# Leaving the normalized residual unscaled until the next stage adds to it

**Trace summary.** One profiled execution on the slowest core, in us unless ns is written; L12 is line 12 of the kernel. 1 busy time (PEld: TensorE's weight loads), 2 busy tenths in 40 slices (PEclk: granted clock), 3 DMA queues, 4 the chain that ended last, 5 costly groups with the idle time before them and its releaser, 6 DMA issues.

```text
span 3217.1 us, 47892 instructions; the slowest of 8 cores (3190.9 to 3217.1 us)
## 1 busy us (share of the span) xinstructions
PE 2965.0 (92%) x16416; PEld 1382.1 (43%) x16416; DVE 1500.9 (47%) x2556; ACT 1102.3 (34%) x1684; POOL 395.5 (12%) x521
## 2 busy tenths in 40 slices
PE   5998989889998999878999999999999999988997
PEld 2444444434443444333444444444444444434453
DVE  0226465673345236745432354664443245675633
ACT  0213434352223225444321232433322125446432
POOL 1001111100000003223000010100000001314200
PEclk8999999989998789989999999999999999989998
DMA  9775366759899877768874734334344443423351
GB/s 196 184 178 131 99 187 180 190 152 227 225 237 216 233 177 192 188 160 205 217 230 154 224 125 139 110 99 131 132 132 139 143 138 121 148 96 120 117 178 63
DMA packets 173193, 523.86 MB, mean 163 GB/s; under 512 B 19744, under 2 KB 24736, under 8 KB 172704
## 3 DMA queue, kind: packets, MB, share of 16 engines
q1 hardware_dynamic: 106112, 353.80, 32.7%
q0 software_dynamic: 32032, 99.89, 20.0%
q10 hardware_dynamic: 34816, 67.12, 6.6%
HBM read 480.42 MB, written 140.20 MB: 193 GB/s over the span
## 4 chain that ended last, share of the span: by engine, by line
PE 70%; DMA 13%; DVE 7%; issue 5%; ACT 3%; POOL 1%; ACTq 0%; DVEq 0%; another core or an unknown queue 0%; SPq 0%; POOLq 0%
PE ps L782 69%; DMA ret_s<-s_regC 7%; DVE s_xa L1386 3%; DMA wbf<-s_wb 3%; DMA s_xb<-xT 1%; DMA s_regC<-sret 1%; ACT s_reg L1149 1%; ACT L1149 1%; ACT s_regC L1149 1%; DVE s_reg L1389 1%; DVE s_reg L1650 1%; PE ps L786 0%; DVE s_fp L1386 0%; ACT s_xb L1149 0%; DVE s_regC L1389 0%
## 5 line engine op out<-in xcount | busy, mean ns | idle before, releaser
L782 PE MATMUL ps<-s_xb,s_wb 128*128 128x512 bf16 x7296 | 1687.0, 389 | 98.5 <-DMA s_xb<-xT 21.5
L782 PEld LDWEIGHTS ps<-s_xb,s_wb 128*128 128x128 bf16 x7296 | 718.5, 100 | 990.4 <-issue 235.9
L782 PE MATMUL ps<-s_reg,s_wb 128*128 128x512 bf16 x3856 | 885.1, 387 | 39.3 <-DVE s_regC L1389 13.6
L1386 DVE TENSOR_TENSOR s_reg<-ps,s_reg 128x512 bf16<-128x512 f32 x352 | 242.0, 690 | 1031.9 <-PE ps L782 775.2
L1149 ACT ACTIVATE s_reg<-ps 128x512 bf16<-128x512 f32 x520 | 302.6, 595 | 933.9 <-PE ps L782 895.0
L782 PEld LDWEIGHTS ps<-s_reg,s_wb 128*128 128x128 bf16 x3856 | 377.6, 99 | 502.0 <-issue 94.8
L1149 ACT ACTIVATE s_xb<-s_xa 128x512 bf16<-128x512 f32 x192 | 120.5, 629 | 530.7 <-DVE s_xa L1389 424.4
L1718 POOL DMA_DIRECT2D s_wb<-wts x185 | 99.3, 540 | 1234.9 <-PE ps L782 903.1
L1149 ACT ACT_TABLE_LOAD x133 | 170.6, 1283 | 76.9 <-PE ps L782 70.5
L1389 DVE SCALAR_TENSOR_TENSOR s_xa<-ps,s_xa 128x512 f32<-128x512 f32 x128 | 88.0, 687 | 213.2 <-PE ps L782 213.0
L1149 ACT ACTIVATE s_xb<-s_xa,s_ptab 128x512 bf16<-128x512 f32 x160 | 118.7, 805 | 88.1 <-DVE s_xa L1386 88.1
(11 more groups left out here) (108 smaller groups left out, 1628.0 us busy)
## 6 DMA issues: line engine op xcount, KB each, us to landing
s_wb<-wbf SPq DMA_DIRECT2D x433, 512.0 KB, 3.5
s_wb<-wts POOLq DMA_DIRECT2D x177, 512.0 KB, 8.5
wbf<-s_wb SPq DMA_DIRECT2D x177, 512.0 KB, 6.9
s_regC<-sret ACTq DMA_DIRECT2D x64, 512.0 KB, 6.1
ret_s<-s_regC ACTq DMA_DIRECT2D x64, 512.0 KB, 7.8
s_xa<-xT SPq DMA_DIRECT2D x16, 512.0 KB, 10.7
yT<-s_xa SPq DMA_DIRECT2D x16, 512.0 KB, 6.2
s_wb<-wbf SPq DMA_DIRECT2D x12, 416.0 KB, 3.8
```

The costliest lines, as they stand in the source:

```text
L782: return e.matmul(out, lhs, rhs, start=start, stop=stop)
L1386: return e.tensor_tensor(out=out, in0=x, in1=y, op=op)
```

**Starting point.**

| | us |
|---|---|
| median of 3 runs | 3199.74 (3196.71 to 3206.11) |
| the profiled execution's own time | 3218.7 |
| its span, core 5 (the slowest of 8, which span 3190.9 to 3217.1) | 3217.1 |
| TensorE matmul busy (PE) | 2965.0 (92%) |
| VectorE busy (DVE) | 1500.9 (47%) |
| ScalarE busy (ACT) | 1102.3 (34%) |
| GpSimd busy (POOL) | 395.5 (12%) |
| granted TensorE clock, core 5 | 0.956 of full speed |

**Computes.**

```python
for layer in range(DEPTH):                       # DEPTH = 2, D_MODEL = 1024, ALPHA = sqrt(2)
    x = layer_norm(ALPHA * x + 0.5 * swiglu(x, ffn1_w_in[layer], ffn1_w_out[layer]), ln_g[layer, 0], ln_b[layer, 0])
    if layer % 2 == 0: m = retention_mixer(x, ...)   # 4 heads, rotary, chunkwise state
    else:              m = rglru_mixer(x, ...)       # conv of 4, gates, linear recurrence
    x = layer_norm(ALPHA * x + m, ln_g[layer, 1], ln_b[layer, 1])
    x = layer_norm(ALPHA * x + 0.5 * swiglu(x, ffn2_w_in[layer], ffn2_w_out[layer]), ln_g[layer, 2], ln_b[layer, 2])

def layer_norm(x, g, b):
    mu = mean(x); var = mean(square(x - mu))
    return (x - mu) * rsqrt(var + LN_EPS) * g + b
```

**Change tried.**

`xa` keeps the bare normalized value. The units `lk` and `xscale` are gone. The gain times ALPHA becomes the per-partition scalar of the addition of the stage's first output block sum; the offset times ALPHA is never added to `xa` before the mean is subtracted: the squares take it as a bias, the first sum takes the sum of the eight offsets, and the subtraction of the mean adds it. FFN stages work on twice the value (factor 2 instead of the 0.5 on the matmul result), with four times the epsilon.

```diff
-            if not final:
-                for q in range(8):
-                    o.at(ln_at + 21.4 + 2.0 * q, ("lk", g, k, c, q))
...
-                    ts(pder[:, 0:96], ptab[:, 0:96], ALPHA, None, MUL, None).then_inc(*CON.tick("pder"))
+                    for part in (0, 48):
+                        for k in range(5):
+                            o = part + 8 * k
+                            ts(pder[:, o:o + 8], ptab[:, o:o + 8], ALPHA * sum_scale(k + 1), None, MUL, None).then_inc(*CON.tick(("pder", part, k)))
+                    w.wait_ge(CON, ("pder", 48, 4))
+                    e.tensor_reduce(out=pder[:, 106:111], in_=pder[:, 48:88].rearrange("p (k n) -> p k n", k=5), axis=mybir.AxisListType.X,
+                                    op=ADD).then_inc(*CON.tick("pder"))
...
-                elif kind == "xscale":
-                    g, c = a
-                    w.wait_ge(XAL[c], (g, 3))
-                    for kc in range(KC):
-                        ts(xa[c][:, kc, :], xa[c][:, kc, :], ALPHA, None, MUL, None).then_inc(*XAR.tick((g, 0, c, kc)))
...
-                            act(xb[c][:, oc, :], xa[c][:, oc, :], AF.Square).then_inc(*SQ.tick((g, k, c, oc)))
+                            if k == 0:
+                                act(xb[c][:, oc, :], xa[c][:, oc, :], AF.Square).then_inc(*SQ.tick((g, k, c, oc)))
+                            else:
+                                act(xb[c][:, oc, :], xa[c][:, oc, :], AF.Square, bias=PD(48 + (k - 1) * 8 + oc)).then_inc(*SQ.tick((g, k, c, oc)))
...
+                        src = ps(("out", g, k, c, hd, oc))[:, :]
+                        x = xa[c][:, oc, :]
+                        if hd > 0:
+                            w.wait_ge(Z, (g, k, c, hd - 1, oc))
+                            i = tt(x, src, x, ADD)
+                        elif k == 0:
+                            w.wait_ge(XAL[c], (g, 3))
+                            i = stt(x, x, 2.0 * ALPHA, src, MUL, ADD)
                         else:
-                            w.wait_ge(Z, (g, k, c, hd - 1, oc))
-                        src = ps(("out", g, k, c, hd, oc))[:, :]
-                        if k in FFN_STAGES:
-                            i = stt(xa[c][:, oc, :], src, 0.5, xa[c][:, oc, :], MUL, ADD)
-                        else:
-                            i = tt(xa[c][:, oc, :], src, xa[c][:, oc, :], ADD)
+                            w.wait_ge(CON, "pder")
+                            w.wait_ge(XBR, (g, k, c, oc))
+                            i = stt(x, x, PD((k - 1) * 8 + oc), src, MUL, ADD)
...
-                            tt(lsum[c][:], xa[c][:, 0, :] if oc == 1 else lsum[c][:], xa[c][:, oc, :], ADD).then_inc(*SUM.tick((g, k, c, oc)))
+                                i = tt(lsum[c][:], lsum[c][:], x, ADD)
+                            elif k == 0:
+                                i = tt(lsum[c][:], xa[c][:, 0, :], x, ADD)
+                            else:
+                                i = stt(lsum[c][:], xa[c][:, 0, :], PD(106 + k - 1), x, ADD, ADD)
+                            i.then_inc(*SUM.tick((g, k, c, oc)))
...
-                        tt(xa[c][:, kc, :], xa[c][:, kc, :], mean[:, :], SUB).then_inc(*SUB_.tick((g, k, c, kc)))
+                        if k == 0:
+                            i = tt(xa[c][:, kc, :], xa[c][:, kc, :], mean[:, :], SUB)
+                        else:
+                            i = stt(xa[c][:, kc, :], xa[c][:, kc, :], PD(48 + (k - 1) * 8 + kc), mean[:, :], ADD, SUB)
+                        i.then_inc(*SUB_.tick((g, k, c, kc)))
...
-                elif kind == "lk":
-                    g, k, c, kc = a
-                    w.wait_ge(XBR, (g, k + 1, c, kc))
-                    w.wait_ge(CON, "pder")
-                    ts(xa[c][:, kc, :], xa[c][:, kc, :], PD(k * 8 + kc), PD(48 + k * 8 + kc), MUL, ADD).then_inc(*XAR.tick((g, k + 1, c, kc)))
```

More of the change, by code:

```diff
@@ L65 @@
 CT_LAY, CT_W = _layout([("ksc", 16), ("kdec", 16), ("geps", 16), ("triS", SC), ("kscS", 4), ("kdecS", 4),
-                        ("gepsS", 4 * SC), ("rowmask", SB), ("lneps", 1), ("quarter", 1), ("one", 1)])
+                        ("gepsS", 4 * SC), ("rowmask", SB), ("lneps", 1), ("lneps4", 1), ("quarter", 1), ("one", 1)])
 PT_LAY, PT_W = _layout([("ln_g", 48), ("ln_b", 48), ("gn_g", 16), ("conv_w", 40), ("conv_b", 10),
@@ L97, in build_ctab @@
     put("lneps", LN_EPS)
+    put("lneps4", 4.0 * LN_EPS)
     put("quarter", 0.25)
@@ L444, in schedule @@
             o.units += [("xa", 0, 1), ("xaS",)]
-        if kind == "up" and k == 0 and arg == 12:
-            o.units += [("xscale", g, c)] + ([("xscaleS",)] if c == 1 and g == 0 else [])
+        if kind == "up" and k == 0 and g == 0 and c == 1 and arg == 12:
+            o.units.append(("xscaleS",))
         if kind == "out" and k == 0 and c == 0 and arg == 0:
@@ L473, in schedule @@
                 o.at(ln_at + 13.4, ("lbS", k))
-            if not final:
-                for q in range(8):
-                    o.at(ln_at + 21.4 + 2.0 * q, ("lk", g, k, c, q))
-            elif g + 1 < NG:
+            if final and g + 1 < NG:
                 o.at(ln_at + 3.4, ("xb", g + 1, c))
@@ L512, in done_in, with sum_scale @@
     return [oc for oc in range(KC) if n * 16 < (oc + 1) * nk <= (n + 1) * 16]
+def sum_scale(k):
+    return 2.0 if k in FFN_STAGES else 1.0
 SCHED, USES = schedule()
@@ L599, in build_once @@
         ptab = sb("ptab", [128, PT_W], F32)
-        pder = sb("pder", [128, 96 + 10], F32)
+        pder = sb("pder", [128, 96 + 10 + 6], F32)
         pdh = sb("pdh", [128, 20], F32)
@@ L1211, in scalar @@
                     w.wait_ge(LNV, (g, k, c))
-                    act(lvar[:, 0:wid], lvar[:, 0:wid], AF.Ln, bias=CT("lneps"), scale=1.0).then_inc(*LNL.tick((g, k, c)))
+                    act(lvar[:, 0:wid], lvar[:, 0:wid], AF.Ln, bias=CT("lneps4" if k in FFN_STAGES else "lneps"), scale=1.0).then_inc(*LNL.tick((g, k, c)))
                     w.wait_ge(LNL, (g, k, c))
@@ L1409, in vector @@
                     ts(PD(96, 106), PD(96, 106), -0.5 * LRU_C, None, MUL, None).then_inc(*CON.tick("cl"))
-                elif kind == "xscale":
-                    g, c = a
-                    w.wait_ge(XAL[c], (g, 3))
-                    for kc in range(KC):
-                        ts(xa[c][:, kc, :], xa[c][:, kc, :], ALPHA, None, MUL, None).then_inc(*XAR.tick((g, 0, c, kc)))
                 elif kind == "xscaleS":
                     w.wait_ge(XALS, 0)
-                    ts(xaS[:], xaS[:], ALPHA, None, MUL, None).then_inc(*XAR.tick("S"))
+                    ts(xaS[:], xaS[:], 2.0 * ALPHA, None, MUL, None).then_inc(*XAR.tick("S"))
                 elif kind == "up":
@@ L1436, in vector @@
                         w.wait_ge(OUT, (g, k, c, hd, oc))
-                        if hd == 0:
-                            w.wait_ge(XAR, (g, k, c, oc))
-                        else:
-                            w.wait_ge(Z, (g, k, c, hd - 1, oc))
-                        src = ps(("out", g, k, c, hd, oc))[:, :]
-                        if k in FFN_STAGES:
-                            i = stt(xa[c][:, oc, :], src, 0.5, xa[c][:, oc, :], MUL, ADD)
-                        else:
-                            i = tt(xa[c][:, oc, :], src, xa[c][:, oc, :], ADD)
+                        src = ps(("out", g, k, c, hd, oc))[:, :]
[6 more added lines that the diff above has]
+                            i = stt(x, x, 2.0 * ALPHA, src, MUL, ADD)
+                        else:
+                            w.wait_ge(CON, "pder")
+                            w.wait_ge(XBR, (g, k, c, oc))
+                            i = stt(x, x, PD((k - 1) * 8 + oc), src, MUL, ADD)
                         i.then_inc(*Z.tick((g, k, c, hd, oc)))
@@ L1464, in vector @@
                         pv = b[:, 0:KC * SC].rearrange("p (k n) -> p k n", k=KC)
[L1465 to L1469, removed]
+                        tt(xaS[:], pv, xaS[:], ADD).then_inc(*ZS.tick((k, hd)))
                         if kind == "outS" or hd == HEADS - 1:
@@ L1757, in gpsimd @@
                         w.wait_ge(LPS, (k, "z"))
-                        e.tensor_scalar(out=xaS[:], in0=xaS[:], scalar1=ALPHA, scalar2=None, op0=MUL).then_inc(*LPS.tick((k, "xa")))
+                        e.tensor_scalar(out=xaS[:], in0=xaS[:], scalar1=ALPHA * sum_scale(k + 1), scalar2=None, op0=MUL).then_inc(*LPS.tick((k, "xa")))
                 elif kind in ("rq", "rk"):
```

**Outcome.** About level: a run takes 0.17% less time than it did.

The changed kernel takes 3196.22 us, the kernel before 3201.84 us (medians of 21 runs each, taken together). The ratio is 0.9983, with a 95% interval of 0.9975 to 0.9991: 0.0017 x 3201.84 = 5.4 us faster, between 2.9 and 8.0 us. Medians here are of all executions; ratios leave out those that fell into a slower state.

What follows compares the result with a forecast made beforehand. TensorE was taken to bound the kernel, its matmuls busy for 92% of the span. Half of up to 19 us from the recurrence, with possibly a few us elsewhere, was put at 10 us net: 3190 us, between 3172 and 3206.

Steps and rivals of the forecast that it cites:

- faster by over 0.3%: Whole kernel: the outcome held most likely, chance 0.5, against 0.36 for within 0.3% and 0.14 for slower.
- the term that carried the sum: Recurrence: rewrites in VectorE's list ahead of the convolution's copies; four stages could return up to 19 us, half counted.
- a place counted at a few us: Retention, counted together with the FFNs: a few us more may come back there.
- VectorE loses 103.6 us, which pays only where its list is late: VectorE, whole kernel: 160 rewrites (92.5 us) and 32 scalings (11.1 us) go; pays only where a matmul needs something late.
- The recurrence is where this can hurt; half of 19 us comes back: Recurrence: TensorE waited 29.1 us for the convolution's copies; eight rewrites are 4.9 us per chunk, up to 19 us in all.
- A few us more may come back in retention and in the FFNs: Retention and FFN stages: a few us of possible gain besides the recurrence.
- The operations that take over cost what they cost now: VectorE's addition and subtraction of the mean: durations stay at 680 ns and 678 ns.
- Slower by up to 27 us through longer squares, with nothing regained: ScalarE's normalizations: longer squares and shifted waits delay them by 27 us, about 3215 us partly hidden; slower has chance 0.14.

**Why the prediction was right, and where its reasons failed.**

The forecast was 3190 us (3172 to 3206), a gain of 10 us; the kernel takes 3196.22 us instead of 3201.84, 5.4 us less (ratio 0.9983, 0.9975 to 0.9991). Direction and range held, but the outcome, 0.17% faster, is not the one held most likely (faster by over 0.3%, chance 0.5). The place of the gain was wrong, and one cost was put at nothing. That the total came out near is in part luck: the term that carried the sum brought about 2 us of shorter waits, a place counted at a few us brought 8.3, and a price that was not expected took part of that back.

**The main cause.** The gain comes from 16 of the 192 removed operations, the rewrites of the residual behind the first normalization of the first group. There both chunks enter retention close together (their subtractions of the mean begin at 270.1 and 298.8 us on core 1), TensorE has matmuls for only 30.6 of the 45 us from 305 us on, and VectorE's ordered list had the rewrites ahead of the rotary products that TensorE needs. The stretch from 305 to 381 us shrank from 75.5 to 67.2 us, and TensorE's waits in it from 16.1 to 9.2 us (mean of six cores). With the change made at that place alone the kernel took 0.9984 of the time of the kernel before (0.9970 to 0.9997) and 67.3 us there; with the 16 rewrites put back into the changed kernel the stretch was 75.3 us again and the ratio 1.0029 (1.0009 to 1.0049). With the same 16 only moved 70 us later in VectorE's list the ratio was 0.9982 (0.9970 to 0.9994), with no work removed. So it is their place in the list, more than VectorE's load, that cost the time, though in the trace of that last run 5.3 of 8.6 us came back behind the stretch. The size of the whole gain is less sure than its place: a second comparison, on another chip, gave the change 0.9998 (0.9971 to 1.0024), with the same 67.2 us in the stretch.

**"VectorE loses 103.6 us, which pays only where its list is late."** Right. VectorE's busy time fell by 76.9 us and the kernel gained 5.4.

**"The recurrence is where this can hurt; half of 19 us comes back."** This step failed. It was the largest term: up to 19 us of rewrites were seen behind a wait of 29.1 us for the convolution's copies. TensorE's wait for the convolution's copies went from 28.6 to 26.5 us (mean of eight cores). The forecast read it from one row of the waits, which says that VectorE was late but not what it was doing. The timeline ahead of one such wait, 5.42 us long, on core 3 of the kernel before (start, length, engine, operation):

```profile
1362.09 0.53 DVE L1394 TENSOR_SCALAR s_xa<-s_xa,s_pder 128x512 f32<-128x512 f32 x1
...
1364.16 4.03 DVE L1389 SCALAR_TENSOR_TENSOR s_reg<-ps,s_ptab,s_reg 128x511 f32<-128x511 f32 x6 [1.53 <-ACT s_reg L1149]
1368.11 0.53 DVE L1389 SCALAR_TENSOR_TENSOR s_reg<-s_cc,s_ptab,s_reg 128x1 f32<-128x1 f32 x3
1368.90 0.55 DVE L1389 SCALAR_TENSOR_TENSOR s_reg<-s_cc,s_ptab,s_reg 128x2 f32<-128x2 f32 x3 [0.25 <-DVE s_reg L1389]
1369.36 0.35 DVE L1633 COPY s_cc<-ps 128x3 f32<-128x3 f32 x2
...
1369.66 3.36 PE L782 MATMUL ps<-s_xb,s_wb 128*128 128x512 bf16 x8 [5.42 <-DVE s_cc L1633]
```

The convolution's own operations fill the time before the copy, from 1364.16 on. The rewrite ran earlier, and VectorE then sat idle for 1.53 us until ScalarE released the convolution: this rewrite cost nothing. Of the six such waits on this core only one, of 1.51 us at 2703.3 us, has rewrites (two, 1.77 us) in the unbroken run of VectorE's work that ends in the copy; in the changed kernel it is 0.16 us.

**"A few us more may come back in retention and in the FFNs."** Mis-sized: the first entry into retention alone gave 8.3 us, and is where the gain lies.

**"The operations that take over cost what they cost now."** This cost was put at nothing. The row used as a measure, 680 ns, had a constant as its scalar; with one value per partition the addition and the subtraction take 742 ns, 320 times: (742 - 680) x 320 = 20 us of VectorE. The trace of the kernel before had a row with such a value, the convolution's own multiply and add, at 740 ns:

```profile
L1389 DVE SCALAR_TENSOR_TENSOR s_reg<-ps,s_ptab,s_reg 128x511 f32<-128x511 f32 x40 | 28.7, 740 | 8.2 <-ACT s_reg L1149 8.2
```

The squares take 720 ns instead of 630 in the mean, 14 us of ScalarE, about half of the 27 us that the forecast allowed for them.

Three runs bear on how much of the gain this took back. Without the per-partition operands (offset left out, one constant for the gain) the kernel was at 0.9957 (0.9941 to 0.9972) of the kernel before instead of 0.9983: 0.0026 x 3201.84 = 8.3 us. The two intervals lie just apart; on the chip of that run the change itself had 0.9998 (0.9971 to 1.0024). With the 16 rewrites put back, and 176 still gone, the kernel was slower than before (1.0029, 1.0009 to 1.0049). The same forms put into the kernel before, its data unchanged, gave 1.0016, with an interval (0.9989 to 1.0044) that holds no loss at all. The traces decide what this last time does not. TensorE's waits on core 1 for VectorE's sum of the output blocks (total us, times, longest us), in the kernel before, the changed kernel, the changed kernel without per-partition operands, and the kernel before with the longer forms:

```profile
PE ps L782 <- DVE s_lsum L1386: 13.5, 6, 6.6
PE ps L785 <- DVE s_lsum L1392: 14.8, 6, 7.7
PE ps L785 <- DVE s_lsum L1389: 13.5, 6, 6.6
PE ps L782 <- DVE s_lsum L1387: 15.2, 6, 7.7
```

And, in the same order, for VectorE's s_regC from 2250 us on:

```profile
PE ps L782 <- DVE s_regC L1386: 6.7, 4, 4.8
PE ps L785 <- DVE s_regC L1392: 8.2, 4, 4.8
PE ps L785 <- DVE s_regC L1389: 6.7, 4, 4.8
PE ps L782 <- DVE s_regC L1387: 8.2, 4, 4.8
```

A wait for ScalarE's s_xb there was 6.0, 6.6, 6.0 and 6.6 us. The waits follow the form of the operations, not the rewrites and not the data: 3.4 us more in the changed kernel, 3.8 us in the kernel before with the longer forms. So the price is shown to reach TensorE; these waits make up less than half of the 8.3 us, and where the rest was paid stays open.

**Slower by up to 27 us through longer squares, with nothing regained.** This did not come about. The squares did lengthen, by 90 ns each, but the kernel is not slower; how much of the price came through them and how much through VectorE's operations was not separated.

**What to carry to other kernels.**

In these traces small work in an engine's ordered list cost nothing where the engine would have sat idle, and most of its length where a waiting matmul needed the next entry, so look in the timeline at what stands directly ahead of the late operation before crediting a removal to a wait. Moving the 16 rewrites gained as much, within the intervals (ratio 0.9982), as rewriting the whole normalization (0.9983). When a constant becomes a value per partition, price the operation from a row that has such an operand: here it added some 60 ns to 680 on VectorE and 90 ns to 630 on ScalarE.

**What the runs showed of the hardware that was not expected.**

In the stretch where the first group enters retention (about 305 to 381 us) and just ahead of it, a rewrite of 128x512 float32 on core 1 took 540 ns in the median and up to 2465 ns. The longest ran beside GpSimd's additions: it began at 334.95 us, 0.3 us after a pair of them had begun, and ended at 337.4 us, 0.3 us after the pair. The next longest, of 1.48 us, also ended 0.3 us after such a pair, at 298.9 us. The Trainium skill, "SBUF — State Buffer", section "Who interferes with whom", says that a tensor_scalar of VectorE, where its operands allow, can run in a mode that uses both of its port pairs, one of which it shares with GpSimd, and that whoever issues first then holds the shared pair for the whole instruction. The lengthened rewrites agree with that; no run here tested it by itself.

Of the 8.3 us that the change gained in this stretch, 6.9 us are shorter waits (16.1 to 9.2 us, mean of six cores) and 1.4 us are faster matmuls. TensorE's granted clock has two levels in these traces, full (2.4 GHz) and half of it (1.2 GHz, 0.50 below). The windows of the entry on core 1 before (PE, PEld, DVE, ACT and POOL busy us, granted clock, DMA share, GB/s):

```profile
309.80:323.40 13.60, 5.67 (x23) 2.67 (x24) 10.63 (x16) 9.36 (x17) 4.43 (x4) 0.50 0.00 1
323.40:347.30 23.90, 19.85 (x106) 9.01 (x105) 14.42 (x28) 8.25 (x13) 6.15 (x7) 1.00 0.19 45
347.30:354.10 6.80, 5.51 (x28) 2.45 (x27) 2.33 (x6) 0.00 (x0) 4.09 (x6) 0.50 0.34 54
```

and after:

```profile
314.00:320.80 6.80, 5.23 (x16) 2.26 (x17) 1.27 (x3) 4.63 (x11) 1.49 (x1) 0.50 0.00 0
320.80:345.00 24.20, 22.00 (x130) 10.30 (x128) 12.64 (x28) 8.06 (x13) 8.81 (x10) 1.00 0.23 52
```

Before, the clock fell at 309.8 us, while TensorE waited 2.88 us for GpSimd's sum, and again at 347.3 us, just behind the 3.70 us wait for VectorE's products. After, it fell once, at 314.0 us, within a wait of 7.0 us for ScalarE. Over the six cores it stood at the lower level for 13.7 to 20.5 us of the stretch before and for 6.8 to 10.2 us after. So a wait that was taken away here gave back a little more than its own length.
